# A four-layer convolution and retention trunk on eight cores: output projections by token blocks, with the next layer's norm behind them

## The edit

- The modulation weights are laid out by output tile in memory, so that each load takes runs of 4 KB a partition; the first norm waits for 16 of layer 0's 24 modulation groups, and the other 8 are done inside layer 0. The sums of the first norm are done before the modulation.
- The layer barriers are gone. Waits on single results stand in their place.
- The last output projection of every layer goes by token blocks: block 0 for all eight feature tiles, block 1, block 2. The norm of block 0 for the next layer stands behind the fourth tile of block 1. The next layer starts on block 0 and does the norms of blocks 1 and 2 between its first projections.
- The convolution's output weights (8 tiles) and the last head's output weights are loaded whole, into memory that is free by then; the eight convolution tiles are issued between the loads of the g weights.
- The token order is by block, so a block holds whole segments; the sigmoid has tiles of its own.

The core of the diff:

```diff
-    adaw_d = din("adaw", [4, D, 3 * D])
+    adaw_d = din("adaw", [4, 24, 128, 1024])
...
+        CWO = [AR[:, 20480 + i * 2048:22528 + i * 2048] for i in range(8)]
...
+        WO3 = AR[:, 10240:14336].rearrange("p (c n) -> p c n", c=4)
...
+        PAIR0 = [(ct, bi) for bi in BI for ct in range(2)]
+        AB = PAIR0 + [(ct, bi) for ct in range(2, 16) for bi in BI]
...
-        def layer_end(q, l):
-
-            for c in (pe_done, act_done, dve_done):
-                q.wait_ge(c, ("end", l))
+            return [(0, ot) for ot in range(16, 24) if l == 0] + [(m, ot) for m in {0: (1, 2), 2: (3,)}.get(l, ()) for ot in range(24)]
...
+            def tail(l, out):
+
+                for ft in range(8):
+                    out(ft, 0)
+                for ft in range(4):
+                    out(ft, 1)
+                rms_sums(l + 1, 0)
+                for ft in range(4, 8):
+                    out(ft, 1)
+                for ft in range(8):
+                    out(ft, 2)
+
             def conv_layer(l):
-                for bi in BI:
-                    rms_sums(l, bi)
-                for ct in range(2):
-                    for bi in BI:
-                        conv_ab(l, ct, bi)
+                for ct, bi in PAIR0:
+                    conv_ab(l, ct, bi)
+                    if l > 0 and ct == 1 and bi < 2:
+                        rms_sums(l, bi + 1)
...
-                for ft in range(8):
-                    wv = WB[ft % 2][:, 0:2048].rearrange("p (c m) -> p c m", c=16)
-                    for bi, (t0, n) in enumerate(BLKS):
-                        po = claim(("o", l, ft, bi))
-                        q.wait_ge(wb_in[ft % 2], ("o", l, ft))
-                        q.wait_ge(dve_done, ("z", l, 15, bi))
-                        for c in range(15):
-                            e.matmul(by_phase(po, bi), lhsT=wv[:, c, :], rhs=conv_out(c, bi), start=(c == 0), stop=False)
-                        e.matmul(by_phase(po, bi), lhsT=wv[:, 15, :], rhs=conv_out(15, bi), start=False, stop=True).then_inc(*pe_done.mark(("o", l, ft, bi)))
+                tail(l, lambda ft, bi: conv_o(l, ft, bi))
+
+            def conv_o(l, ft, bi):
+                wv = CWO[ft].rearrange("p (c m) -> p c m", c=16)
+                po = claim(("o", l, ft, bi), ring=CONV)
+                q.wait_ge(cwo_in[ft], l)
+                q.wait_ge(dve_done, ("z", l, 15, bi))
...
+            def ret_out(l, h, ft, bi):
+                w = WO[ft // 2 % 2][:, :, (ft % 2) * 128:(ft % 2 + 1) * 128] if h < 3 else WO3[:, :, ft * 128:(ft + 1) * 128]
+                n = BLKS[bi][1]
+                ta, tb = 4 * bi, min(4 * bi + 4, 10)
+                po = claim(("o", l, h, ft, bi), ring=ALL if h < 3 else CONV)
+                if h < 3:
                     q.wait_ge(wo_in[ft // 2 % 2], (l, h, ft // 2))
-                    q.wait_ge(act_done, ("z", l, h, 4))
-                    pov = po[:, :n].rearrange("p (f t m) -> p f t m", t=tb - ta, m=32)
-                    for c in range(3):
...
             def ret_layer(l):
                 for bi in BI:
-                    rms_sums(l, bi)
-                for which in (1, 0):
-                    for bi in BI:
+                    for which in (1, 0):
                         ret_qk(l, 0, which, bi)
-                for t in range(10):
-                    ret_vg(l, 0, 0, t)
+                    if bi == 0:
+                        rms_sums(l, 1)
+                    for t in range(4 * bi, min(4 * bi + 4, 10)):
+                        ret_vg(l, 0, 0, t)
+                    if bi == 0:
...
+                tail(l, lambda ft, bi: ret_out(l, H - 1, ft, bi))
+
+            for bi in BI:
+                rms_sums(0, bi)
+            for ot in range(16):
                 mod_group(0, ot)
-            pe_done.table[("end", -1)] = pe_done.n
-            layer_end(q, -1)
             for l in range(NL):
                 todo.extend(todo_of(l))
                 if l % 2 == 0:
                     conv_layer(l)
                 else:
                     ret_layer(l)
-                pe_done.table[("end", l)] = pe_done.n
-                layer_end(q, l)
-            for bi in BI:
-                rms_sums(NL, bi)
+            rms_sums(NL, 1)
+            rms_sums(NL, 2)
...
+            def tail(l):
+                rms_squares(l + 1, 0)
+                if l + 1 < NL:
+                    rms_ht(l + 1, 0)
+
             def conv_layer(l, j):
-                for bi in BI:
-                    rms_squares(l, bi)
-                    rms_ht(l, bi)
-                for ct in range(2):
+                if l == 0:
                     for bi in BI:
-                        conv_sigmoid(l, ct, bi)
+                        rms_ht(l, bi)
+                for ct, bi in PAIR0:
+                    if l > 0 and ct == 0:
+                        if bi == 0:
+                            rms_squares(l, 1)
+                            rms_ht(l, 1)
+                        elif bi == 1:
+                            rms_squares(l, 2)
+                        else:
+                            rms_ht(l, 2)
+                    conv_sigmoid(l, ct, bi)
...
+                rms_squares(l, 1)
+                rms_ht(l, 1)
+                for t in range(4):
+                    ret_v(l, 0, t)
+                rms_squares(l, 2)
+                rms_ht(l, 2)
+                for t in range(4, 8):
...
+            def rms_rs(l, bi):
+                t0, n = BLKS[bi]
+                q.wait_ge(pe_done, ("sqmm", l, bi, 7))
+                rs = rsb(l, bi)
+                if bi > 0 and l > 0:
+                    q.wait_ge(dve_done, ("xn", l, bi - 1, 7))
+                elif l > 0 and l % 2 == 0:
+                    q.wait_ge(pe_done, ("ro", l - 1, H - 1, 9))
+                e.tensor_scalar(out=rs, in0=ps[PSTAT][:, :n], scalar1=EPS, scalar2=None, op0=ALU.add).then_inc(*dve_done.mark(("eps", l, bi)))
+                dve_done.table[("free", ("ms", l, bi))] = dve_done.n
+                q.wait_ge(act_done, ("sqrt", l, bi))
+                e.reciprocal(out=rs, in_=rs).then_inc(*dve_done.mark(("rs", l, bi)))
+
...
+            def tail(l, add):
+                for ft in range(8):
+                    add(ft, 0)
+                for ft in range(4):
+                    add(ft, 1)
+                rms_scale(l + 1, 0)
+                for ft in range(4, 8):
+                    add(ft, 1)
+                for ft in range(8):
+                    add(ft, 2)
+
             def conv_layer(l, j):
+                if l > 0:
+                    for which in range(2):
+                        q.wait_ge(pe_done, ("vg", l - 1, H - 1, which, 9))
                 e.memset(WB[0][:, 0:2880], 0.0)
                 e.memset(WB[1][:, 0:2880], 0.0).then_inc(*dve_done.mark(("up0", l)))
+                if l > 0:
+                    rms_scale(l, 1)
+                    q.wait_ge(pe_done, ("zt", l - 1, H - 1, 4))
+                else:
+                    for bi in BI:
+                        rms_scale(l, bi)
                 q.wait_ge(dve_done, ("up0", l))
-                for bi in BI:
-                    rms_scale(l, bi)
+                for i, (ct, bi) in enumerate(PAIR0):
+                    conv_u(l, ct, bi)
+                    if l > 0 and (ct, bi) == (1, 0):
+                        rms_scale(l, 2)
+                    if bi == 2:
+                        conv_pads(l, ct)
...
             def ret_layer(l):
-                ret_columns(l)
-                ret_decays(l, 0)
-                for bi in BI:
-                    rms_scale(l, bi)
+                rms_scale(l, 1)
                 for which in (1, 0):
-                    for bi in range(2):
-                        ret_rope(l, 0, which, bi)
+                    ret_rope(l, 0, which, 0)
+                rms_scale(l, 2)
+                for which in (1, 0):
+                    ret_rope(l, 0, which, 1)
...
+                    if 2 <= ct < 10:
+                        conv_wo(l, j, ct - 2)
+
+            def conv_wo(l, j, ft):
+                q.wait_ge(pe_done, ("y", l, 15, 3))
+                for k in range(2):
+                    q.wait_ge(c_in[k], ("c", l, 6 + k))
+                e.dma_start(out=CWO[ft], in_=cwout_d[j, ft], max_dma_last_dim=4096).then_inc(*cwo_in[ft].mark(l))
...
+                for c in range(4):
+                    ret_wo(l, j, 2, c)
+                q.wait_ge(pe_done, ("sc", l, 3, 4))
+                q.wait_ge(dve_done, ("qs", l, 3, 2))
+                e.dma_start(out=WO3.rearrange("p c n -> p (c n)"), in_=rwout_d[j, 3], max_dma_last_dim=4096).then_inc(*wo3_in.mark(l))
...
-            for k in range(6):
-                e.dma_start(out=ADA0[:, :, k * 512:(k + 1) * 512], in_=av0[:, :, k * 512:(k + 1) * 512]).then_inc(*ada0_in[k].mark("w"))
+            for k in range(4):
+                e.dma_start(out=ADA0[:, 4 * k:4 * k + 4], in_=adaw_d[0, 4 * k:4 * k + 4].rearrange("o p x -> p o x")).then_inc(*ada0_in[k].mark("w"))
```

(111 more changed lines are left out.)

131 lines of the change are left out of this document (61 added, 70 removed).

## What the kernel has to compute

```python
for i in range(4):                        # even i: conv_mixer, odd i: retention_mixer
    sh, sc, gt = split(silu(cond) @ ada_w[i] + ada_b[i])     # 1024 -> 3 x 1024
    h = rms_norm(x, norm_g[i]) * (1 + sc) + sh
    x = x + gt * mixer(h)
y = rms_norm(x, final_norm_g)

def conv_mixer(h):                        # inner width 2048
    a, b, g = split(h @ w_in)
    u = depthwise_conv(a * sigmoid(b), width=31) + dw_b
    u = silu(layer_norm(u))
    return (u * silu(g)) @ w_out

def retention_mixer(h):                   # 4 heads, dk 256, dv 512, chunks of 128, two directions
    q, k, v, g = split(h @ w_in); q, k = rope(q), rope(k)
    o_f, s_f = retention_scan(q, k, v); o_b, s_b = retention_scan(reversed)
    return (head_norm(o_f + o_b) * silu(g)) @ w_out, (s_f, s_b)
```

## Where the time went without the edit

| what | value |
| --- | --- |
| time, median of 3 runs | 1964.2 us (1962.58 to 1978.8) |
| the profiled execution, its own time | 1958.97 us |
| its span (slowest core) | 1957.4 us; all cores 1946.7 to 1957.4 |
| PE busy | 1632.2 us (83%) |
| DVE busy | 1087.2 us (56%) |
| ACT busy | 830.7 us (42%) |
| first a/b projection starts (chain of waits) | 102.75 us |
| PE idle before the norm sums (L383), released by ACT's squares (L608) | 135.4 us, 13 times |
| PE idle before the modulation matmuls (L370), released by the DMA of their weights | 57.5 us, 6 times |
| HBM read / written | 203.32 / 47.19 MB |

### Its profile

The page is one execution under the profiler, slowest core; times in us unless marked ns, Lnnn a source line. Parts: engine busy times, 40 slices in busy tenths (PEclk is TensorE's granted clock), DMA queues, the critical chain, the costliest instruction groups (busy, mean ns, idle before and its releaser), DMA issues.

```text
span 1957.4 us, 29078 instructions; the slowest of 8 cores (1946.7 to 1957.4 us)
## 1 busy us (share of the span) xinstructions
PE 1632.2 (83%) x9369; PEld 859.7 (44%) x9496; DVE 1087.2 (56%) x1864; ACT 830.7 (42%) x1626; POOL 172.8 (9%) x245
## 2 busy tenths in 40 slices
PE   0289998799839999999849999789974998989883
PEld 0046665355414444444415566435432454444441
DVE  0555544395255656565775455259426465656476
ACT  0432222573065554546443222277224655454632
POOL 1012212010100010100001210001010000010000
PEclk9999999899969999999979999999986999999996
DMA  9579999034343363541227974304353436264223
GB/s 208 88 85 146 139 138 130 15 56 65 70 81 89 105 130 87 108 119 65 65 57 103 142 116 93 68 12 60 60 100 51 118 71 134 77 129 97 87 49 113
DMA packets 202707, 182.44 MB, mean 93 GB/s; under 512 B 89280, under 2 KB 145600, under 8 KB 202048
## 3 DMA queue, kind: packets, MB, share of 16 engines
q0 software_dynamic: 128736, 92.29, 35.9%
q1 hardware_dynamic: 73824, 88.28, 14.2%
HBM read 203.32 MB, written 47.19 MB: 128 GB/s over the span
## 4 chain that ended last, share of the span: by engine, by line
PE 65%; DVE 10%; ACT 8%; issue 6%; DMA 6%; SPq 3%; another core or an unknown queue 1%; POOL 0%; DVEq 0%; ACTq 0%; POOLq 0%
PE ps L466 11%; PE ps L393 11%; PE ps L447 7%; PE ps L458 6%; PE ps L404 6%; PE ps L539 5%; PE ps L517 3%; DVE TF L966 3%; DMA ADA<-rwout 2%; DMA AR<-adaw 2%; SPq L1249 2%; PE ps L383 2%; DVE RSB L865 2%; DVE AR L928 2%; ACT HT L623 2%
## 5 line engine op out<-in xcount | busy, mean ns | idle before, releaser
L466 PE MATMUL ps<-WB,HT 128*128 128x512 bf16 x1096 | 276.4, 393 | 6.8 <-ACT AR L777 5.9
L393 PE MATMUL ps<-HT,WA 128*128 128x512 bf16 (+1 forms) x1314 | 269.4, 345 | 1.7
L933 DVE SCALAR_TENSOR_TENSOR XT<-ps,MOD,XT 128x512 f32<-128x512 f32 (+1 forms) x240 | 150.9, 658 | 196.5 <-PE ps L448 106.3
L404 PE MATMUL ps<-AR 128*128 128x320 bf16 x1024 | 166.8, 308 | 18.2 <-DMA AR<-WB 18.2
L393 PEld LDWEIGHTS ps<-HT,WA 128*128 128x128 bf16 x1344 | 131.2, 98 | 112.5 <-issue 3.0
L466 PEld LDWEIGHTS ps<-WB,HT 128*128 128x128 bf16 x1120 | 111.7, 101 | 144.7 <-issue 26.8
L883 DVE TENSOR_TENSOR AR<-ID,ARF 128x1152 bf16<-128x1152 bf16 x128 | 166.0, 1351 | 14.1 <-PE ps L406 14.0
L383 PE MATMUL ps<-TB,ONESD 128*128 128x512 bf16 (+1 forms) x115 | 50.3, 488 | 141.1 <-ACT TB L608 135.4
L899 DVE TENSOR_TENSOR WB<-ps,TF 128x512 bf16<-128x512 f32 (+1 forms) x96 | 57.8, 602 | 183.1 <-ACT TF L633 183.0
L539 PE MATMUL ps<-AR,ADA 128*128 128x512 bf16 (+1 forms) x576 | 137.9, 352 | 10.3 <-DMA ADA<-rwout 5.6
L633 ACT ACTIVATE TF<-ps 128x512 f32<-128x512 f32 (+1 forms) x96 | 50.3, 526 | 218.4 <-PE ps L394 214.4
(11 more groups left out here) (172 smaller groups left out, 2651.9 us busy)
## 6 DMA issues: line engine op xcount, KB each, us to landing
st<-FST SPq DMA_DIRECT2D x160, 256.0 KB, 2.5
WA<-cwin POOLq DMA_DIRECT2D x32, 512.0 KB, 6.2
WB<-rwvg POOLq DMA_DIRECT2D x16, 1024.0 KB, 12.4
FST<-adaw POOLq DMA_DIRECT2D x48, 256.0 KB, 8.0
AR<-WB SPq DMA_DIRECT2D x256, 45.0 KB, 4.0
WA<-cwin POOLq DMA_DIRECT2D x32, 256.0 KB, 3.9
WB<-cwout POOLq DMA_DIRECT2D x16, 512.0 KB, 5.3
FST<-ext SPq DMA_DIRECT2D x16, 512.0 KB, 4.8
```

The costliest lines, as they stand in the source:

```text
L393: e.matmul(pa[:, :n], lhsT=WA[sl][:, w_, kt, :], rhs=HT[:, kt, t0:t0 + n], start=(kt == 0), stop=False)
L404: e.matmul(pyv, lhsT=DGM[c][:, g, j, :], rhs=U4[sl][:, c, g, :, j:j + SEGM], start=(j == 0), stop=False)
L466: e.matmul(pv[:], lhsT=HT[:, kt, t * 128:(t + 1) * 128], rhs=wv[:, kt, :], start=(kt == 0), stop=False)
L933: e.scalar_tensor_tensor(out=XT[:, ft, t0:t0 + n], in0=pbank(key)[:, :n], scalar=MODS[l][:, 16 + ft, cond_of(bi):cond_of(bi) + 1], in1=XT[ ...
```

## Expected

TensorE was taken to bound the kernel inside layers and to idle at the start, three boundaries and end. Gains 41 + 46 + 14 + 13 = 114, less 8 lost, net 106, gave 1858 us, range 1828 to 1893.

## Timing with the edit

Change in run time: +1.1%.

The changed kernel is slower: 1981.6 us (median of 20 runs) against 1962.2 us (median of 20), a ratio of 1.011 with a 95% interval of 1.0089 to 1.0131: a small loss, but clear of noise. Two of the 20 executions before ran in a slower state of the chip (2184.3 and 2209.0 us) and don't count in the ratio. The profiled execution has spans of 1953.9 to 1977.8 us over the cores and its own time is 1979.3 us.

The account below looks back on a forecast made before the run.

Parts of the forecast that it names:

- what stands against the gain: Convolution layers: eight output weight loads share the DMA with the g weights; 8 us lost, net gain 106.
- The strongest way to the other side: Late g weights and depthwise stage stalled on DMAs, each by tens of us, give back 114: 1985 us; slower got 0.01.
- Start: Kernel start: 16 modulation groups, not 24, and early sums bring the first projection from 102.75 to near 61; 41 us gained.
- Boundaries behind the convolutions: Two boundaries of 44 us: block 0's norm covered, 10 of 33 us idle kept for blocks 1 and 2; gain 23 each.
- Boundary behind the retention: 28.7 us idle there; short tail and only 7 us a block from a convolution's first pair, about half stays: gain 14.
- End: 30.4 us idle at the end; block 0's norm and store move under the projection, VectorE has adds and norm: gain 13.
- g projections: Convolution layers' g stretch: output weights squeezed into eight of sixteen tiles, 16 + 22 us of DMA in 35; up to 4 lost each.

Follow-up runs that it names:

- a/b weights issued first: Changed kernel with four tiles, next pair's a/b weights issued between the first and last four modulation loads: 1959.6 us, 0.9961 of before.

## Afterwards

### Why the prediction was wrong

The forecast was 1858 us (1828 to 1893), with a chance of 0.01 for slower by over 1%; 1981.6 came, against 1962.2 before. The main cause of the measured outcome is a part of the diff that the forecast neither names nor costs: the tiles in memory for modulation weights went from six to four while the loads for each pair of channel tiles went from six to eight. GpSimd, which issues the weight loads in order, then stands until TensorE has used the first four, with the next a/b weights behind it. With eight tiles and all else of the change kept, the kernel took 1890.9 us, 90.7 less; the kernel before with four tiles took 2032.9 us in one run, 64 over the 1969.0 beside it. Without the shortage of tiles the change is worth 66 to 78 us: 66 by the profiled spans, 71 against 1962.2, 78 against the 1969.0 measured beside it.

- **The step that failed** is the one on what stands against the gain. It counted bytes against DMA time (the g weights and the output weights together, up to 4 us a layer) and left the depthwise stage at no loss. It asked whether the DMA engines have time, not when each load may be issued. That stretch had a DMA share of 0.92 before, and it fell to 0.57 while the stretch grew from 252.8 to 325.9 us: the engines were idle for long times because loads couldn't be issued, and fully busy in the gaps of TensorE that followed (share 1.08 in one of 12 us). The strongest way to the other side did name a stall on the DMAs of the depthwise stage, by tens of us with a total of 1985 us, but for the bytes of the added groups, and it got a chance of 0.01. That its time nearly came true is coincidence: the same bytes with four more tiles to land in took 256.7 us.
- **Start, 41 us forecast:** 32.2. It supposed the first a/b projection at 61 us; it came at 70.3. ScalarE's squares of block 0 each wait about 3 us for their input activations, whose loads share the time with the weights (DMA share 0.80), so block 0's last square is done at 38.4 us and block 2's reciprocal at 54.3; VectorE takes the modulation adds only behind them, then clears the padding (two memsets of 2.46 us, 58.3 to 63.8) and only then scales. TensorE stands 13.4 us for that just before its first a/b projection.
- **Boundaries behind the convolutions, 23 us each, 46 in all:** the boundaries themselves gave 42.6 and 45.1, as block 0's norm was indeed covered by the output projection, where TensorE was busy 72.24 of 73 us. But the norms of blocks 1 and 2 are now in the retention layer, whose stretch from the first q/k projection to the last output projection grew from 413.7 to 438.3 us. One wait of 10.7 us in it is a v projection that waits for VectorE's rope of block 0, which stands behind its norm of block 1; 6.5 us are a wait of the last output projection for VectorE's adds; and TensorE's busy time is 8 us longer, mostly by the 24 matmuls of the norm's sums, which were in the boundary before. The second retention layer grew the same way, from 418.8 to 441.6. Net 18 and 22, so 40 in all against 46 (36 with eight tiles); the term was roughly right.
- **Boundary behind the retention, 14 us:** about 5. The 37.7 us before it went to 0.9, and 32.3 came back in layer 2's a/b and depthwise stretch (276.3 against 244.0, in the run with eight tiles), 19.9 of them as two waits for the norms of blocks 1 and 2 (11.5 and 8.4 us) and 6.3 as a wait for a/b weights, told below. The forecast had said that a convolution's first pair covers only 7 us a block. It missed that the covered part is smaller still, since TensorE comes to block 1's sums only behind those 7 us. The changed kernel there (start, us, instruction):

```profile
1028.73 1.03 PE L393 MATMUL ps<-TB,ONESD 128*128 128x512 bf16 x4
1029.20 2.19 ACT L643 ACTIVATE TB<-XT 128x512 bf16<-128x512 f32 x4 [7.69 <-PE ps L393]
...
1033.60 3.35 DVE L921 RECIPROCAL RSB<-RSB 128x512 f32<-128x512 f32 x1 [0.82 <-ACT RSB L646]
1037.06 5.39 DVE L943 SCALAR_TENSOR_TENSOR TF<-XT,GM,RSB 128x512 f32<-128x512 f32 x8
...
1043.41 3.15 PE L403 MATMUL ps<-HT,WA 128*128 128x512 bf16 x7 [11.50 <-ACT HT L658]
```

ScalarE had four squares ready, stood 7.69 us until TensorE's sums freed a tile, and the rest of the norm is then uncovered.

- **End, 13 us:** 39.4 us from the last output projection's start to the end became 24.8, so 14.6. The projection itself grew by a wait of 6.9 us, for VectorE's adds, as VectorE is busy with block 0's norm.
- **g projections, up to 4 us lost in each layer:** 5.7 and 5.5, and 6.8 and 8.2 with eight tiles.
- **The first pair of channel tiles,** which no term covers: it now goes block by block, so both of its weight tiles come free only at its end. In the changed kernel GpSimd issued the next a/b weights at 87.8 and 89.5 us and TensorE, done at 89.0, stood until 94.9. With eight tiles that wait is 6.7 us in layer 0 and 6.3 in layer 2; the kernel before, which finishes one channel tile before the other, has none. No run changed this order alone, so the cause is read from the trace and not tried.

Without the shortage of tiles the sum was thus 66 us where 106 were forecast, in the spans of the run with eight tiles: 30.0 at the start, 36.3 and 5.0 at the boundaries, 14.1 at the end, less 15.0 in the g projections and 4.4 in layer 0's a/b, depthwise and the two statistics stretches. The shortage of tiles, 86 by the same spans, turned it into a loss.

The Trainium skill, "DMA: Bandwidth & Descriptors", section "Anatomy of one DMA — SWDGE (gpsimd) path", says that DMA engines do not wait on semaphores: any wait is made on the issuing sequencer before dispatch. By that rule everything behind a waiting load is held too, and the trace agrees: the a/b weights were issued at 122.91, 3 us after the matmul that the modulation loads in front of them waited for, in a stretch with a DMA share of 0.57.

### What to carry to other kernels

Where a load shares a queue with others, count the tiles it can land in against the loads asked for between two uses: if there are fewer tiles, the last loads are issued only when the first are used, and everything behind them comes as late. A change in the order of use belongs to this count too, since it moves the time at which a tile comes free. A DMA share that falls while the stretch gets longer tells this from a lack of bandwidth, and idle tiles of another stage may mend it. When a barrier goes, look for its wait again inside the next stage: of some 125 us that the three boundaries gave up here, about 80 came back there.

### What the runs showed of the hardware that was not expected

- The granted TensorE clock was lower where TensorE had gaps of some 10 us in every 40: 0.97 (before), 0.96 (eight tiles), 0.91 (a/b weights issued first) and 0.87 (changed) in the same stretch of layer 0, where nearly the same matmuls are busy for 233 us before, 239 with eight tiles and 251 changed. It is low right behind a gap and back soon: 0.66 from 138 to 143 us and 1.00 from 143 to 150. Behind the gap that ends at 137.26 the first two groups of eight a/b matmuls take 3.0 and 2.3 us from start to start and the later ones 1.7, so that gap cost about 1.9 us beyond its own length. Seven such gaps fit the 12.5 us of busy time between eight tiles and four.
- With the modulation weights laid out so that a partition reads 4 KB at once, packets under 512 B fell from 89,280 to 15,552, and the software queue's share of the DMA engines from 35.9% to 29.1% at the same 92.29 MB. In layer 0's stretch it is 74.5% before and 55.2% with eight tiles, at 20.45 and 22.55 MB. No time was won with it where TensorE set the pace: that stretch took 252.8 and 256.7 us, the second with eight groups more to load. The layout alone wasn't tried.
